# First transfers of a two-layer convolution trunk, in another order

**Trace summary.** How to read it: one execution, slowest core, us unless ns; L and a number is a source line. 1 busy time by engine, 2 the same in 40 slices (tenths; PEclk the granted TensorE clock), 3 DMA queues, 4 the chain that set the end, 5 groups by cost and what they waited for, 6 DMA issues and landing times.

```text
span 2263.7 us, 35536 instructions; the slowest of 8 cores (2230.7 to 2263.7 us)
## 1 busy us (share of the span) xinstructions
PE 2173.9 (96%) x11328; PEld 1077.2 (48%) x11328; DVE 1338.4 (59%) x1919; ACT 695.1 (31%) x1147; POOL 349.1 (15%) x436
## 2 busy tenths in 40 slices
PE   5999999999999999999999799999999999999998
PEld 3454545454545454544444355555555544444443
DVE  5775666665656666523333365656666549777773
ACT  4641111111111111122222233333333455444441
POOL 3310000000000000000000123232323301221112
PEclk9999999999999999988899899999999999999999
DMA  8615320204242201386672455455444366565544
GB/s 204 173 49 95 76 56 20 56 22 74 45 70 48 47 20 50 100 204 180 176 208 68 85 134 124 122 138 121 122 120 120 108 201 179 150 189 167 170 128 149
DMA packets 154984, 258.53 MB, mean 114 GB/s; under 512 B 11728, under 2 KB 114288, under 8 KB 152112
## 3 DMA queue, kind: packets, MB, share of 16 engines
q1 hardware_dynamic: 137472, 184.93, 28.7%
q0 software_dynamic: 17328, 71.31, 15.6%
HBM read 192.99 MB, written 88.24 MB: 124 GB/s over the span
## 4 chain that ended last, share of the span: by engine, by line
PE 83%; DVE 5%; DMA 4%; issue 3%; SPq 2%; POOL 1%; ACT 1%; DVEq 0%; ACTq 0%; POOLq 0%
PE D L307 39%; PE D L356 17%; PE D L326 11%; PE D L394 6%; PE D L420 5%; PE D L374 3%; DMA UR<-U 2%; POOL RS L859 1%; DVE CVB L760 1%; SPq L1023 1%; SPq L1035 1%; DMA XS<-xin 1%; DVE CVB L765 1%; DVE OB L781 1%; PE D L339 1%
## 5 line engine op out<-in xcount | busy, mean ns | idle before, releaser
L307 PE MATMUL D<-HN,WA 128*128 128x512 bf16 (+2 forms) x4608 | 898.8, 357 | 8.4 <-ACT HN L483 5.5
L307 PEld LDWEIGHTS D<-HN,WA 128*128 128x128 bf16 x4608 | 449.7, 98 | 446.3 <-issue 11.6
L356 PE MATMUL D<-HN,WAB 128*128 128x512 bf16 (+3 forms) x2304 | 474.1, 361 | 0.4 <-DVE U L708 0.4
L356 PEld LDWEIGHTS D<-HN,WAB 128*128 128x128 bf16 x2304 | 209.9, 98 | 219.1 <-issue 3.9
L326 PE MATMUL D<-WOA,GT 128*128 128x512 bf16 (+1 forms) x1056 | 260.4, 410 | 0.0
L394 PE MATMUL D<-HN,WZ 128*128 128x512 bf16 x1024 | 227.6, 381 | 19.6 <-ACT SZB L549 16.1
L708 DVE SCALAR_TENSOR_TENSOR U<-SG,D 128x512 bf16<-128x512 f32 (+3 forms) x144 | 90.9, 631 | 228.8 <-PE D L356 208.3
L666 DVE SCALAR_TENSOR_TENSOR AA<-PC,PAR,AA 128x512 f32<-128x512 f32 (+2 forms) x288 | 200.4, 696 | 31.4 <-DVE AA L662 1.8
L657 DVE TENSOR_TENSOR PC<-D,XV 128x512 f32<-128x512 f32 (+2 forms) x144 | 91.6, 636 | 207.3 <-PE D L307 206.9
L907 POOL TENSOR_TENSOR ACC<-ACC,CVS 128x1024 f32<-128x1024 f32 x64 | 150.7, 2355 | 395.5 <-DVE CVS L731 395.5
L859 POOL TENSOR_TENSOR RS<-MS,CST 128x1 f32<-128x1 f32 (+1 forms) x98 | 105.2, 1073 | 662.6 <-DVE MS L628 662.6
(11 more groups left out here) (67 smaller groups left out, 1621.2 us busy)
## 6 DMA issues: line engine op xcount, KB each, us to landing
CVd<-CVS SPq DMA_DIRECT2D x64, 512.0 KB, 3.5
CVB<-CVd SPq DMA_DIRECT2D x128, 256.0 KB, 3.8
UR<-U SPq DMA_DIRECT2D x256, 64.5 KB
XS<-xin SPq DMA_DIRECT2D x32, 512.0 KB, 5.0
XR<-xin SPq DMA_DIRECT2D x32, 512.0 KB, 5.7
H2d<-H SPq DMA_DIRECT2D x32, 512.0 KB, 6.4
OB<-H2d POOLq DMA_DIRECT2D x32, 512.0 KB, 6.3
out<-OB POOLq DMA_DIRECT2D x32, 512.0 KB, 3.7
```

Of the source, the lines that this page charges most:

```text
L307: ins = e.matmul(bank, lhsT=WA[j % 4][:, wi, kc, :], rhs=HN[:, kc, TOFF[t]:TOFF[t] + TLEN[t]], start=(kc == 0), stop=(kc == KC - 1))
L356: ins = e.matmul(bank, lhsT=WAB[j % 4][:, h, kc, :], rhs=b_view(j, t, HNP[:, kc]), start=(kc == 0), stop=(kc == KC - 1))
```

**Starting point.**

| what | value |
|---|---|
| time, median of 3 (range) | 2245.79 us (2244.45 to 2489.55) |
| the profiled execution's own time | 2265.31 us |
| its span, slowest core (core 4) | 2263.7 us |
| spans of the eight cores | 2230.7 to 2263.7 us |
| TensorE matmuls busy | 2173.9 us (96%) |
| VectorE, ScalarE, GpSimd busy | 1338.4, 695.1, 349.1 us |
| chain that ended last: TensorE | 83% |
| chain that ended last: XS<-xin transfers | 1% |

**Task.**

```python
D_MODEL, BATCH, SEQ, DEPTH, D_INNER, N_META = 1024, 4, 8192, 2, 2048, 16

def mixer_short_conv(h, w_in, conv_w, conv_b, w_out):
    proj = jnp.einsum("btd,de->bte", h, w_in)                 # (B, T, 4*D_INNER)
    bg, cg, xv, z = jnp.split(proj, 4, axis=-1)
    v = bg * causal_dwconv(cg * xv, conv_w, conv_b)           # 3 taps
    return jnp.einsum("bte,ed->btd", jax.nn.silu(z) * v, w_out)

def reference(x, meta, norm_g, ...):
    meta_b = jnp.broadcast_to(meta, (bsz, N_META, D_MODEL))
    h = jnp.concatenate([meta_b, x], axis=1)                   # (B, N_META+SEQ, D)
    for i in range(DEPTH):
        hn = rmsnorm(h, norm_g[i])
        if i % 2 == 0:
            y = mixer_short_conv(hn, ...)
        else:
            y = mixer_conformer_conv(hn, ...)                  # GLU, 31 taps, layernorm, gate
        h = h + y
    return rmsnorm(h, final_g)[:, N_META:]
```

**Modification.** The norm vector's transfer is issued ahead of row block 1 instead of behind it. Of the four transfers of the first weight set, the first quarter (xv) stays at the start; the other three (cg, z, bg) are issued once row block 3 has landed, after GpSimd's reciprocal root of block 2 and before that of block 3. The second set, `load_wa(1)`, is issued where it was, behind the root of block 3.

```diff
+            def load_w0(wi):
+                e.dma_start(out=WA[0][:, wi].rearrange("a k m -> a (k m)"), in_=wa_d[0][:, wi * D:(wi + 1) * D]).then_inc(d_w0[wi], 16)
+
...
             e.iota(IDX[:], pattern=[[1, 128]], base=0, channel_multiplier=-1).then_inc(s_idx, 1)
-            for wi in range(4):
-                e.dma_start(out=WA[0][:, wi].rearrange("a k m -> a (k m)"), in_=wa_d[0][:, wi * D:(wi + 1) * D]).then_inc(d_w0[wi], 16)
+            load_w0(0)
             e.wait_ge(s_cst, 1)
-            for k in range(-6, -2):
+            for k in range(-6, -3):
                 around(k)
+            e.wait_ge(d_x[3], 16)
+            for wi in range(1, 4):
+                load_w0(wi)
+            around(-3)
             load_wa(1)
             for k in range(-2, 0):
                 around(k)
...
             load_x(0)
+            e.dma_start(out=GA0[:], in_=gam_d[0]).then_inc(d_ga[0], 16)
             load_x(1)
-            e.dma_start(out=GA0[:], in_=gam_d[0]).then_inc(d_ga[0], 16)
             load_x(2)
             load_x(3)
             e.dma_start(out=PAR[:], in_=par_d[:, :]).then_inc(d_par, 16)
```

**After the run.** New time over old: 1.0022, so close to no change.

The changed kernel took 2251.75 us (median of 20 runs, lowest 2247.08) beside 2248.09 us for the kernel before in the same comparison. The ratio is 1.0022, with a 95% interval of 1.0013 to 1.0031: slower by some 4.9 us (0.0022 x 2245.8).

The account below looks back on a forecast made before the run. TensorE, 96% busy over the whole span, was taken as the bound, with only its idle start to win: 5 us won, nearly all given back waiting for WA1, so 2245.8 - 1 = 2244.8 us, range 2239.5 to 2250.

Parts of the forecast that it names:

- The first projection starts earlier: Unit 0 on core 4: moving three first-weight transfers (0.79 MB, 6 us) starts it some 5 us earlier, near 22.7 us.
- Nearly all of it is lost in the wait for the second weight set: Before unit 1, same tile: TensorE finishes unit 0 near 30.5 us, then waits some 5.5 us for WA1.
- The 1 us that some cores were to keep: Cores where unit 1 began a little after WA1's landing may keep about 1 us of the gain.
- The second set lands at 36 us as before, since no bytes are added: WA1, last on its queue: bytes ahead of it are only reordered, so it still lands near 36 us.
- the likeliest case: Whole kernel: 5 us won at the first projection, nearly all given back waiting for WA1; 2244.8 us.
- Unit 1 at full pace in the likeliest case: Unit 1's first matmuls: no slow-pace cost counted in 2244.8 us; unit 0's was about 1.8 us (4.77 against 2.98).
- the slower side: Extra block loads delay WA1 by some 4 us and unit 1 starts at slow pace, about 1.8 us in unit 0: 2251 us.
- The sum: Whole kernel: 2245.8 us less 1 us kept gives 2244.8 us.

**Why the prediction was wrong.**

The forecast was a small gain of 1 us to 2244.8 us, in a range up to 2250; it measured 2251.75 us, 0.22% slower than before. The main cause: on the mean of the cores the second weight set lands 4.0 us later, so that unit 1, the second unit of projections on the first tile, starts 3.5 us later, and its first 16 matmuls then take 2.0 us longer.

- **The first projection starts earlier: right, in part.** Forecast 5 us earlier on core 4, near 22.7 us; measured 23.43 us there, 4.2 us earlier, and 3.4 us on the mean of the cores (27.34 to 23.94). TensorE had come to the end of unit 0 on core 4 at 32.95 us, not near 30.5. On core 0 the square of block 4, which waited for its transfer before (0.88 us, at 23.06 us), now started at 19.48 us without such a wait; transfers no longer ended this stretch, the engines' own chain did. How much each of its steps took back was not isolated.
- **Nearly all of it is lost in the wait for the second weight set: right, and more than all.** Unit 1 uses the same tile and needs that set; it began right when the set landed. With unit 1 alone computed from the first set, its wait was gone and unit 2 started 3.3 us ahead of the kernel before, in place of 5.5 us behind it. The early start only moved TensorE's idle time from ahead of unit 0 to ahead of unit 1, where it came out longer (6.2 us on the mean). The 1 us that some cores were to keep was kept by none: unit 2 is later on all eight, by 4.2 to 8.0 us.
- **The second set lands at 36 us as before, since no bytes are added: wrong, and the first failed step.** It landed 4.0 us later on the mean (39.37 against 35.33 us). Row blocks are released by the norms of earlier ones; with the norms earlier, up to the landing on core 0 the plain queue had moved 6.69 MB instead of 5.81 MB, 3.5 us more of all transfer engines, and the engines were unused for 0.9 us more. With row blocks 10 and up held until the set had landed, it came 2.7 us of those 4.0 us sooner. The prediction named this effect, but priced it at nothing in the likeliest case. The weights' own queue tells the same delay: before, the set alone took 13.1 us from issue to landing for 1.05 MB; after, the three deferred quarters and the set took 22.8 us from the first issue for 1.84 MB, 12.5 and 12.4 us per MB (means of the cores). At that rate the 0.79 MB of quarters are 9.8 us more on the queue, and the first issue came only 5.7 us earlier: 4.1 us. Holding the row blocks back shortened the 22.8 us to 20.4 us; what stays of the delay, 1.4 us, was not isolated. The Trainium skill says of such transfers ("DMA: Bandwidth & Descriptors", section "Issuing engines are not separate DMA queues") that, started by different engines, they run on the same 16 and interleave. The trace agrees: row blocks issued by SyncE delayed a set issued by GpSimd, and holding them back brought it forward.
- **Unit 1 at full pace in the likeliest case: wrong, and the second failed step.** The slow pace was named only as the way to the slower side, and it happened. After 4.7 to 7.7 us of waiting, unit 1's first 16 matmuls took 4.94 us on the mean against 2.98; on core 0 the granted clock fell during the wait, was 0.50 (1.2 GHz) from 41 to 44.4 us and 0.98 behind that. The Trainium skill's "TensorE: Matmul & The Clock Gate" (Part 1, on the HAM clock gate) states that an idle array falls to half its clock and returns after a busy stretch; this trace agrees in unit 1. Before, slow matmuls were paid once, in unit 0 (first 16 in 5.05 us on the mean); after, there (5.29 us) and a second time in unit 1. That unit 0's slowness is the same thing is read from its pace alone: the profile's clock column shows 1.00 there.
- **The sum.** Unit 1 starts 3.5 us later and runs 2.0 us longer (4.94 less 2.98): 5.5 us, which is the 5.47 us by which unit 2 is later, near the 4.9 us of the ratio. The 2251 us given for the slower side had both terms (4 us of delay and 1.8 us of slow pace); they should have been in the likeliest case, the slow pace above all, as that case itself had TensorE idle for some 5.5 us ahead of unit 1. That the 4 us came so near the 4.0 measured is in part luck, for the prediction works it out from nothing.

**What to carry to other kernels.**

Where the transfer engines are busy throughout, as here from 20 to 41 us, an earlier start of the first stage gains only if the last transfer that the next stage waits for also lands earlier; find that transfer before pricing the order. Loads that are released by progress are not a fixed sum: making the progress faster put more of them ahead of the set here, 13 row blocks in place of 11. And an idle stretch in the middle of TensorE's work can cost more than its own length: here the matmuls behind it took 2.0 us longer, beside the slow start that unit 0 has in both kernels.

**What was not expected of the hardware.**

The second set, issued 3.3 us earlier on core 0 (19.83 against 23.13 us), took 21.0 us to land in place of 13.2 us. The three quarters stood ahead of it on its queue, and the row blocks beside it; engine time for the weights was the same (15.2 and 15.1 us), so the earlier issue bought nothing.

The length of a wait did not tell whether it cost the pace. With row blocks held back, unit 1 on the core that had waited 3.00 us kept a granted clock of 1.00 and took 2.97 us for its first 16 matmuls, while the core that had waited 4.02 us took 5.71 us. But with unit 1 computed from the first set, one core waited only 2.81 us ahead of unit 2, its granted clock was 0.50 from 44 to 46 us, and 15 matmuls took 5.09 us, against 3.40 us on core 0 before. What decides it was not isolated.
